# The inverse of a triangular block multiplied by the power plus the identity, evacuated bank by bank, with one weight block rounded a doubling later

## The chip, the cores and the metric

The kernel runs on one core of one Trainium2 chip. The metric is the device time of one execution in microseconds. A profiled execution also has a span, from its first to its last instruction.

## What is computed

One decoder layer for a prompt of 512 tokens and 8 single-token samples: two token mixers on one projection, cross-attention, and a SwiGLU feed-forward. The change is in the first mixer, an RWKV-7 recurrence with 8 heads of size 64:

```python
def step(S, inp):
    r_t, w_t, k_t, v_t, a_t, b_t = inp
    sa = jnp.einsum("bhij,bhj->bhi", S, a_t)
    S = S * w_t[:, :, None, :] + sa[..., None] * b_t[:, :, None, :] + v_t[..., None] * k_t[:, :, None, :]
    y = jnp.einsum("bhij,bhj->bhi", S, r_t)
    return S, y
```

The kernel doesn't run this token by token. It cuts the prompt into 8 chunks of 64 tokens and solves each chunk as a triangular system. With A the strictly triangular 64x64 matrix of a chunk and head, it needs the inverse of (I - A), which is the finite product (I + A)(I + A^2)(I + A^4)...(I + A^32).

## The kernel before

**Layout.** The 8 heads are worked in 4 pairs (`NP`); a pair's two heads stand in the lower and upper 64 partitions. Within a pair, the 8 chunks go in two halves, q = 0 and 1, of four chunks each. The list `STEPS` has, for each name in gram_b, gram_k, gram_a, tok, akv, dbl0 to dbl5, apply, pw, h, one step for each half; they are followed by the chain over chunks and by y. For a half, `big` holds AT (the power of A, transposed), XI (the running inverse) and PW (the power), 64 columns each and side by side.

**One doubling.** TensorE (`step`, called from `lockstep`) runs small 64x64 f32 matmuls in quarters of the array. For each of two rounds i there are groups of four matmuls. In dbl1 to dbl3 they are: the new AT (64 columns), then AT against XI and PW together (128 columns), then the identity `stack_id` against XI, added into the XI columns, which turns A X into X + A X. dbl4 has no new PW, dbl5 neither a new power. The half's results lie in two PSUM banks, `base` and `base + 1`. VectorE copies the first bank and ScalarE the second into `big`, at the same time.

**Order.** The order on each engine is written out by hand. TensorE goes step by step, both halves of a name and then `LOCK_FILL` slices of the large dense matmuls (L552; a slice is 6 matmuls of 128x260): one slice behind dbl0, dbl2, dbl5 and apply, two behind the others. A step waits for the evacuation of the same half's step before:

```python
upto = k - 1 if k < N_LOCKSTEP else k
pe.wait_ge(step_v, emptied("v", p, upto))
```

`emptied` counts how often an engine has raised `step_v` or `step_a` by a given step. VectorE puts the taps of the causal convolution (L2849, one pass over 512 tokens each) between its evacuations, as many as `TAP_FILL` says: 3, 3, 2 and 2 behind the steps of tok and akv, one behind each step of dbl0 to dbl2 and the first of dbl3, two behind the second of dbl3, none behind dbl4. ScalarE, at the three steps k in `LOCK_END` (second half of tok, of dbl3, of h), takes a finished dense block out (`tile_out` L2011 and L2014, or `gate_b_out`) and then rounds the raw weights of a later block with `split_hi` (L592). GpSimd makes the low part of these weights from that (L1000), and then SyncE may load the next raw block into the slot.

**Lines of the profile.** L1164: every small matmul. L2870: VectorE's dbl0 copy; L2873: its copies of dbl1 to dbl5. L2046, L2048 and L2051: ScalarE's copies of akv, of dbl0 and of dbl1 to dbl5. L2053: apply. L2882: VectorE's step pw. L2857: VectorE's add in the chain. L2866 and L2868: VectorE's masked products of gram_a.

Of the kernel before, what the change touches and what calls it, by code (L numbers as in the profile page):

```python
# [5 lines left out]
ALU = mybir.AluOpType  # L6
ACT = mybir.ActivationFunctionType
AX = mybir.AxisListType

P = 128  # L10
# [92 lines left out]
for _k in range(N_LOCKSTEP):  # L103
    if sum(LOCK_FILL[:_k + 1]) % KT == 0 and LOCK_FILL[_k]:
        LOCK_END[_k] = sum(LOCK_FILL[:_k + 1]) // KT - 1
assert sum(LOCK_FILL) == 3 * KT and sorted(LOCK_END.values()) == [0, 1, 2]


# [28 lines left out]
        return (self.ahead if at[1] < MIX_AHEAD else self.rest)[at]  # L137


def emptied(engine, pair, upto):  # L140

    per_pair = sum(engine in e for _, _, e in STEPS)
    return pair * per_pair + sum(engine in e for _, _, e in STEPS[:upto])


def hybrid_step_kernel(nc, A, O):
# [78 lines left out]
    bh_fm = buf("bh_fm", [P, NC, HS])  # L225
    kh_fm = tmp2[:, 0:T].rearrange("p (c n) -> p c n", n=HS)
    v_chunks = xs[:, 2, 0:T].rearrange("p (c n) -> p c n", n=HS)


    AT, XI, PW, RB, BH, AR, AKV = (slice(HS * j, HS * (j + 1)) for j in range(7))  # L230
# [565 lines left out]
    with nc.Block() as block:  # L796
# [268 lines left out]
        def _(pe):  # L1065
# [106 lines left out]
            def step(p, k):  # L1172
# [33 lines left out]
                if name in ("gram_b", "gram_k"):  # L1206
                    for c, n, i, odd, h in four:
                        lhsT = bi[fm(h), c, 0, :] if name == "gram_b" else kt_fm[fm(h), c, :]
                        mm = small(region(rows(h, odd, False), i, h, 0, 2 * HS), lhsT, ar[fm(h), c, :, :])
                elif name == "gram_a":  # L1210
                    for c, n, i, odd, h in four:
                        mm = small(region(rows(h, odd, False), i, h, 0, HS), ar[fm(h), c, 0, :], bi[fm(h), c, 0, :])
                elif name == "tok":

                    def turns():
                        for i in range(2):
                            at = slice(4 * q + 2 * i, 4 * q + 2 * i + 2)
                            for j, by_chunk in enumerate((kh_fm, v_chunks, bh_fm)):
                                for h in range(2):
                                    mm = tr(ps[:, base + h, 4 * HS * i + HS * j:4 * HS * i + HS * (j + 1)],  # L1220
                                            by_chunk[fm(h), at, :].rearrange("p c n -> p (c n)"), stack_id[fm(h), :])
                        return mm

                    def quarters():
                        for c, n, i, odd, h in four:
                            mm = small(region(rows(h, odd, True), i, h, 3 * HS, 4 * HS), ar[fm(h), c, 0, :], stack_id[fm(h), :])
                        return mm


                    for part in (turns, quarters) if q else (quarters, turns):  # L1230
                        mm = part()
                elif name == "akv":
                    for c, n, i, odd, h in four:
                        r, to = rows(h, odd, False), rows(h, odd, True)
                        mm = small(region(to, i, h, 0, HS), g2[r, n, 0:HS], kv_tok[r, n, HS:2 * HS])
                elif name == "dbl0":
                    for c, n, i, odd, h in four:
                        r, j = rows(h, odd, False), 2 * i + h
                        small(ps[r, base, HS * j:HS * (j + 1)], big[r, n, AT], big[r, n, PW])
                        mm = small(ps[r, base + 1, HS * j:HS * (j + 1)], big[r, n, PW], big[r, n, AT])  # L1240
                elif name.startswith("dbl"):
                    d = int(name[3:])
                    for i in range(2):
                        some = [(n, h, rows(h, odd, d % 2 == 0), rows(h, odd, d % 2 == 1)) for _, n, _, odd, h in four[4 * i:4 * i + 4]]
                        if d < 5:
                            for n, h, r, to in some:
                                small(region(to, i, h, 0, HS), big[r, n, PW], big[r, n, AT])
                        for n, h, r, to in some:
                            width = 1 if d >= 4 else 2
                            small(region(to, i, h, HS, HS * (1 + width)), big[r, n, AT], big[r, n, HS:HS * (1 + width)],  # L1250
                                  stop=False)
                        for n, h, r, to in some:
                            mm = small(region(to, i, h, HS, 2 * HS), stack_id[r, :], big[r, n, XI], start=False)
                elif name == "apply":
                    for c, n, i, odd, h in four:
                        r, to = rows(h, odd, True), rows(h, odd, False)
                        mm = small(region(to, i, h, 0, 2 * HS), big[r, n, XI], big[r, n, 5 * HS:7 * HS])
                elif name == "pw":

                    for c, n, i, odd, h in four:  # L1260
                        r = rows(h, odd, False)
                        mm = small(region(fm(h), i, odd, 0, 2 * HS), big[r, n, AR], big[r, n, 3 * HS:5 * HS])
                elif name == "h":
                    for i in range(2):
                        for m in range(2):
                            for c, n, _, odd, h in four[4 * i:4 * i + 4]:
                                r = rows(h, odd, False)
                                lhsT, rhs = (kv_tok[r, n, 0:HS], kv_tok[r, n, HS:2 * HS]) if m else (big[r, n, BH], big[r, n, AKV])
                                mm = small(region(fm(h), i, odd, 0, HS), lhsT, rhs, start=(m == 0), stop=(m == 1))
                elif name == "y":  # L1270


                    def out(c, h, apart):
                        return ps[fm(h), 5, HS * (c // 2):HS * (c // 2 + 1)] if apart else ps[fm(h), 4, HS * c:HS * (c + 1)]

                    def inner(c, h, m):
                        r, n, apart = rows(h, c % 2, False), c - c % 2 + h, c % 2 != h
                        lhsT, rhs = (big[r, n, AKV], big[r, n, RB]) if m else (kv_tok[r, n, HS:2 * HS], g2[r, n, HS:2 * HS])
                        return small(out(c, h, apart), lhsT, rhs, start=(m == 0 and (apart or c + h == 0)), stop=(m == 1))

                    for c0 in range(0, NC, 2):
                        for j in range(2):
                            for h in range(2):
                                c = c0 + (j if h else 1 - j)
                                if c + h:
                                    small(out(c, h, False), s_all[fm(h), c, :], wg[fm(h), c, 0:HS], stop=(c % 2 != h))
                        for m in range(2):
                            for c in (c0, c0 + 1):
                                for h in range(2):
                                    mm = inner(c, h, m)  # L1290
# [656 lines left out]
        def _(act):  # L1947
# [86 lines left out]
            def step_out(p, k):  # L2034
# [10 lines left out]
                elif name == "akv":  # L2045
                    ins = go(pairs(big[:, cs, AKV]), both(base, 0, HS), ACT.Copy)  # L2046
                elif name == "dbl0":
                    ins = go(big[:, cs, AT], ps[:, base + 1, 0:4 * HS].rearrange("p (c n) -> p c n", c=4), ACT.Copy)  # L2048
                elif name.startswith("dbl"):
                    a, b = {"dbl4": (0, 2 * HS), "dbl5": (HS, 2 * HS)}.get(name, (0, 3 * HS))  # L2050
                    ins = go(big[:, odds, a:b], ps[:, base + 1, :].rearrange("p (i n) -> p i n", i=2)[:, :, a:b], ACT.Copy)  # L2051
                elif name == "apply":
                    ins = go(pairs(big[:, cs, 5 * HS:7 * HS]), both(base, 0, 2 * HS), ACT.Copy)  # L2053
                elif name == "h":
# [67 lines left out]
            for p in range(NP):  # L2122
                b0 = first_block(p)
                for k in range(N_LOCKSTEP):
                    step_out(p, k)
                    if k in LOCK_END and p < NP - 1:
                        j = LOCK_END[k]
                        tile_out(b0 + 4 + j, j, NP * j + p + 1)
                        split_hi(b0 + 6 + j)
                    if k in LOCK_END and p == NP - 1:  # L2130
                        gate_b_out(LOCK_END[k])
                        split_hi(B_GB + LOCK_END[k] + 2)
                if p < NP - 1:
                    prepare(p + 1)

# [619 lines left out]
        def _(dve):  # L2755
# [95 lines left out]
            def step_out(p, k):  # L2851
# [15 lines left out]
                    m = mask_t[:, 0, :].unsqueeze(1).unsqueeze(1).to_broadcast([P, 2, 2, HS])  # L2867
                    ins = tt(pairs(big[:, cs, AT]), both(base, 0, HS), m, ALU.mult)  # L2868
                elif name == "dbl0":
                    ins = V.tensor_copy(big[:, cs, PW], ps[:, base, 0:4 * HS].rearrange("p (c n) -> p c n", c=4))  # L2870
                elif name.startswith("dbl"):
                    a, b = {"dbl4": (0, 2 * HS), "dbl5": (HS, 2 * HS)}.get(name, (0, 3 * HS))
                    ins = V.tensor_copy(big[:, 4 * q:4 * q + 4:2, a:b],  # L2873
                                        ps[:, base, :].rearrange("p (i n) -> p i n", i=2)[:, :, a:b])
                elif name == "y":
                    dve.wait_ge(step_a, emptied("a", p, N_STEPS))
                    for h in range(2):
# [667 lines left out]
```

## Time and profile before

| | |
|---|---|
| median of 3 runs | 1056.07 us (1055.29 to 1059.67) |
| the profiled execution | 1058.24 us |
| its span | 1056.5 us |
| TensorE busy | 1041.1 us, 99% of the span |
| VectorE busy | 680.1 us, 64% |
| ScalarE busy | 503.3 us, 48% |
| GpSimd busy | 356.3 us, 34% |
| mean granted TensorE clock | 0.998 of full speed |

An engine that is busy for its whole span sets the time; an engine with idle time sets it only where another waits for it. The head pairs' steps lie between about 73 and 350 us.

### The profile page before, as it was taken

The page shows a single profiled execution, that of the slowest core. Times are in us where ns is not written, and L with a number is a line of the kernel's source. Part 1 is how long each engine was busy: PE and PEld are TensorE (multiplying, and loading weights), DVE is VectorE, ACT ScalarE, POOL GpSimd, SP SyncE. Part 2 cuts the span into 40 slices and gives each one's busy share as a digit, 9 for nine tenths or more (in the row PEclk, how much of TensorE's full clock was granted, in tenths as well). Part 3 has the DMA queues.
Part 4 walks back from the last instruction along what each step waited for, and adds up shares of the span by engine and source line. Part 5 has one row for each costly group of instructions (what it writes and reads, how often), then busy time and mean ns, then how long its engine had stood idle before and what let it go on. Part 6 is the DMA issues. An engine that isn't in the chain of part 4 may idle for free.

```text
span 1056.5 us, 26383 instructions
## 1 busy us (share of the span) xinstructions
PE 1041.1 (99%) x11199; PEld 981.1 (93%) x11199; DVE 680.1 (64%) x1184; ACT 503.3 (48%) x927; POOL 356.3 (34%) x194
## 2 busy tenths in 40 slices
PE   8999999999999999999999999999999999999998
PEld 8998899998998998899999868989999999999998
DVE  5488788787875666785571691657999989500003
ACT  6453533443434566635462543654666665522232
POOL 4431221321321410255232201353544544444450
PEclk9999999999999999999999999999999999999999
DMA  7321221220223343655154874413334334433222
GB/s 228 89 73 42 61 62 44 61 79 24 61 63 101 113 120 121 200 179 178 53 209 143 266 276 140 145 71 112 104 97 121 104 98 120 159 114 103 81 63 82
DMA packets 164061, 120.44 MB, mean 114 GB/s; under 512 B 5336, under 2 KB 153066, under 8 KB 163433
## 3 DMA queue, kind: packets, MB, share of 16 engines
q1 hardware_dynamic: 159979, 108.08, 33.1%
q10 hardware_dynamic: 3974, 10.80, 3.0%
q8 instruction: 83, 1.36, 0.5%
q14 instruction: 25, 0.20, 0.1%
HBM read 111.04 MB, written 8.30 MB: 113 GB/s over the span
## 4 chain that ended last, share of the span: by engine, by line
PE 84%; DVE 9%; ACT 2%; DMA 2%; issue 2%; POOL 0%; DVEq 0%; SPq 0%; ACTq 0%
PE ps L552 36%; PE ps L1808 15%; PE ps L1164 12%; PE ps L534 10%; PE ps L1875 3%; PE ps L574 2%; DVE conv_y L2849 2%; DVE cache L3285 1%; DMA q_bc<-q_scratch 1%; PE ps L1111 1%; DVE ps L3198 1%; PE ps L600 0%; DMA x_tok<-in_x_prompt_dram 0%; PE ps L1101 0%; DMA w_raw<-in_w_gate_up_dram 0%
## 5 line engine op out<-in xcount | busy, mean ns | idle before, releaser
L1000 POOL TENSOR_TENSOR w_lo<-w_raw,w_hi 128x1024 fp32r<-128x1024 f32 (+2 forms) x83 | 193.4, 2334 | 410.8 <-ACT w_hi L592 358.6
L552 PE MATMUL ps<-h_hi,w_hi 128*128 128x260 f32 x748 | 161.8, 298 | 0.9 <-DVE gate_b L3140 0.6
L552 PE MATMUL ps<-h_hi,w_lo 128*128 128x260 f32 x748 | 150.2, 282 | 0.0
L552 PE MATMUL ps<-h_lo,w_hi 128*128 128x260 f32 x748 | 150.2, 282 | 0.0
L592 ACT ACTIVATE w_hi<-w_raw 128x1024 fp32r<-128x1024 f32 (+2 forms) x95 | 91.2, 965 | 73.0 <-PE ps L552 62.1
L552 PEld LDWEIGHTS ps<-h_hi,w_hi 128*128 128x128 f32 x748 | 115.3, 188 | 10.5 <-issue 4.5
L552 PEld LDWEIGHTS ps<-h_lo,w_hi 128*128 128x128 f32 x748 | 115.1, 188 | 0.0
L552 PEld LDWEIGHTS ps<-h_hi,w_lo 128*128 128x128 f32 x748 | 115.1, 188 | 0.0
L2849 DVE SCALAR_TENSOR_TENSOR conv_y<-glu,prm,conv_y 128x512 f32<-128x512 f32 x120 | 104.0, 867 | 2.5
L3183 DVE TENSOR_TENSOR sq_acc<-sq_acc,sq_tmp 128x264 f32<-128x264 f32 (+2 forms) x35 | 28.6, 817 | 114.6 <-ACT sq_tmp L2708 76.0
L1051 POOL TENSOR_TENSOR w_lo<-w_raw,w_hi 128x512 fp32r<-128x512 f32 x36 | 51.6, 1435 | 98.5 <-ACT w_hi L2591 98.5
L1164 PE MATMUL ps<-big 64*64 64x128 f32 (+1 forms) x1920 | 65.4, 240 | 1.7 <-DVE big L2870 1.0
L1000 POOL TENSOR_TENSOR wx_lo<-w_raw,wx_hi 128x1024 fp32r<-128x1024 f32 x12 | 28.7, 2396 | 100.4 <-ACT wx_hi L592 100.4
L1164 PEld LDWEIGHTS ps<-big 64*64 64x64 f32 x1920 | 51.1, 134 | 7.6 <-DVE big L2870 1.5
L552 PE MATMUL ps<-f_hi,w_hi 128*128 128x260 f32 x264 | 53.2, 283 | 0.3 <-DVE ps L3423 0.3
L552 PE MATMUL ps<-f_lo,w_hi 128*128 128x260 f32 x264 | 53.1, 283 | 0.0
L552 PE MATMUL ps<-f_hi,w_lo 128*128 128x260 f32 x264 | 53.1, 283 | 0.0
L552 PEld LDWEIGHTS ps<-f_hi,w_hi 128*128 128x128 f32 x264 | 40.7, 188 | 0.5 <-issue 0.5
L1808 PE MATMUL ps<-t_lo,w_hi 128*128 128x260 f32 x144 | 40.8, 283 | 0.0
L1808 PE MATMUL ps<-h_lo,w_hi 128*128 128x260 f32 x144 | 40.7, 283 | 0.0
L552 PEld LDWEIGHTS ps<-f_hi,w_lo 128*128 128x128 f32 x264 | 40.7, 188 | 0.0
L1808 PE MATMUL ps<-h_hi,w_hi 128*128 128x260 f32 x144 | 40.6, 282 | 0.0
(569 smaller groups left out, 3073.1 us busy)
## 6 DMA issues: line engine op xcount, KB each, us to landing
w_raw<-in_w_gate_up_dram SPq DMA_DIRECT2D x44, 512.0 KB, 4.6
w_raw<-in_w_in_dram SPq DMA_DIRECT2D x38, 512.0 KB, 3.7
cache<-in_cache_mem_k_dram SPq DMA_DIRECT2D x16, 512.0 KB, 6.3
w_raw<-in_w_down_dram SPq DMA_DIRECT2D x16, 512.0 KB, 3.5
cache<-in_cache_mem_v_dram SPq DMA_DIRECT2D x14, 512.0 KB, 7.0
w_raw<-in_w_k_dram SPq DMA_DIRECT2D x8, 512.0 KB, 3.7
w_raw<-in_w_v_dram SPq DMA_DIRECT2D x8, 512.0 KB, 3.7
w_raw<-in_w_out_dram SPq DMA_DIRECT2D x8, 512.0 KB, 3.8
```

The lines of the kernel that those rows point to most:

```text
L534: mm = nc.tensor.matmul(ps[:, 2 * (b % 2) + h, 0:TOK_N[t][h]], w[:, k, :], x[:, k, TOK[t][h]], start=(k == 0 and n == 0), stop=(k == KT - ...
L552: mm = nc.tensor.matmul(ps[:, 2 * s + a, 0:width], w[:, k, :], x[:, x0 + k, a * width:(a + 1) * width], start=(first and k == 0 and n == 0 ...
L574: mm = nc.tensor.matmul(ps[:, 2 * a + m, :], x[:, k, P * m:P * (m + 1)], wide_rows(w)[:, kk, :], start=(k == 0 and n == 0), stop=(k == KT ...
L592: nc.scalar.activation(weights(b)[0][:, 0:kts], w_raw[:, b % RAW_SLOTS, 0:kts], ACT.Copy).then_inc(w_hi_ready, 1)
L1000: pool.tensor_tensor(lo[:, 0:kts], w_raw[:, b % RAW_SLOTS, 0:kts], hi[:, 0:kts].bitcast(F32), ALU.subtract).then_inc(w_lo_ready, 1)
L1051: pool.tensor_tensor(lo, raw, hi.bitcast(F32), ALU.subtract).then_inc(pair_lo, 1)
L1111: nc.tensor.matmul(ps[:, 2 * b + h, 0:EARLY_N[h]], hi[:, k, :], x[:, k, EARLY[h]], start=(k == 0 and n == 0), stop=False)
L1164: return nc.tensor.matmul(out, lhsT, rhs, start=start, stop=stop)
L1808: mm = nc.tensor.matmul(out, w[:, k, :], x[:, k, :], start=(start and k == 0 and n == 0), stop=(k == KT // 2 - 1 and n == 2), skip_group_c ...
L1875: mm = nc.tensor.matmul(ps[:, 2 * (m % 2) + h, 0:TOK_N[2][h]], w[:, k, :], x[:, k0 + k, TOK[2][h]], start=(j == 0 and k == 0 and n == 0), ...
L2849: link_v(stt(conv_y[:, p, 0:T], src, w, conv_y[:, p, 0:T], ALU.mult, ALU.add))
L3183: ins = tt(sq_acc[:, cols], sq_acc[:, cols], sq_tmp[:, n % 2, cols], ALU.add)
```

## The change

In dbl1 to dbl5 the identity group is gone. VectorE adds the identity to the new power while it takes it out of PSUM, into a new view `at_one` (in a buffer, `tmp1`, that is free at that time), and TensorE multiplies XI by `at_one`. AT against PW becomes a group of its own, 64 wide, in dbl1 to dbl3. ScalarE now copies AT, XI and PW from both banks, and VectorE adds the identity to AT from both banks. The two take turns: VectorE bank 0 while ScalarE bank 1, then each the other one, with a semaphore for each turn. dbl0 swaps its two banks; VectorE makes `at_one`, ScalarE copies PW and, behind VectorE's add, AT. In dbl5 nothing but XI is left, and each engine copies one bank as before. In `LOCK_SPLIT` the `split_hi` that followed dbl3's second half moves behind dbl4's second half.

```diff
+LOCK_SPLIT = {k + 2 if STEPS[k][0] == "dbl3" else k: j for k, j in LOCK_END.items()}
...
+BY_BANK = ("dbl1", "dbl2", "dbl3", "dbl4")
+
+
 def emptied(engine, pair, upto):
 
-    per_pair = sum(engine in e for _, _, e in STEPS)
-    return pair * per_pair + sum(engine in e for _, _, e in STEPS[:upto])
+    done = [engine in e and 1 + (name in BY_BANK) for name, _, e in STEPS]
+    return pair * sum(done) + sum(done[:upto])
...
+    at_one = tmp1[:, 0:T].rearrange("p (c n) -> p c n", n=HS)
...
                 elif name == "dbl0":
                     for c, n, i, odd, h in four:
                         r, j = rows(h, odd, False), 2 * i + h
-                        small(ps[r, base, HS * j:HS * (j + 1)], big[r, n, AT], big[r, n, PW])
-                        mm = small(ps[r, base + 1, HS * j:HS * (j + 1)], big[r, n, PW], big[r, n, AT])
+                        small(ps[r, base, HS * j:HS * (j + 1)], big[r, n, PW], big[r, n, AT])
+                        mm = small(ps[r, base + 1, HS * j:HS * (j + 1)], big[r, n, AT], big[r, n, PW])
...
                         for n, h, r, to in some:
-                            width = 1 if d >= 4 else 2
-                            small(region(to, i, h, HS, HS * (1 + width)), big[r, n, AT], big[r, n, HS:HS * (1 + width)],
-                                  stop=False)
-                        for n, h, r, to in some:
-                            mm = small(region(to, i, h, HS, 2 * HS), stack_id[r, :], big[r, n, XI], start=False)
+                            mm = small(region(to, i, h, HS, 2 * HS), at_one[r, n, :], big[r, n, XI])
+                        if d < 4:
+                            for n, h, r, to in some:
+                                mm = small(region(to, i, h, 2 * HS, 3 * HS), big[r, n, AT], big[r, n, PW])
...
                 elif name == "dbl0":
-                    ins = go(big[:, cs, AT], ps[:, base + 1, 0:4 * HS].rearrange("p (c n) -> p c n", c=4), ACT.Copy)
+                    go(big[:, cs, PW], ps[:, base + 1, 0:4 * HS].rearrange("p (c n) -> p c n", c=4), ACT.Copy)
+                    act.wait_ge(step_v, emptied("v", p, k + 1))
+                    ins = go(big[:, cs, AT], ps[:, base, 0:4 * HS].rearrange("p (c n) -> p c n", c=4), ACT.Copy)
+                elif name == "dbl5":
+                    ins = go(big[:, odds, XI], ps[:, base + 1, :].rearrange("p (i n) -> p i n", i=2)[:, :, XI], ACT.Copy)
                 elif name.startswith("dbl"):
-                    a, b = {"dbl4": (0, 2 * HS), "dbl5": (HS, 2 * HS)}.get(name, (0, 3 * HS))
-                    ins = go(big[:, odds, a:b], ps[:, base + 1, :].rearrange("p (i n) -> p i n", i=2)[:, :, a:b], ACT.Copy)
+                    part = XI if name == "dbl4" else slice(0, 3 * HS)
+                    halves = [ps[:, base + h, :].rearrange("p (i n) -> p i n", i=2)[:, :, part] for h in range(2)]
+                    go(big[:, odds, part], halves[1], ACT.Copy).then_inc(step_a, 1)
+                    act.wait_ge(step_v, emptied("v", p, k) + 1)
+                    ins = go(big[:, 4 * q:4 * q + 4:2, part], halves[0], ACT.Copy)
...
                         tile_out(b0 + 4 + j, j, NP * j + p + 1)
-                        split_hi(b0 + 6 + j)
                     if k in LOCK_END and p == NP - 1:
                         gate_b_out(LOCK_END[k])
-                        split_hi(B_GB + LOCK_END[k] + 2)
+                    if k in LOCK_SPLIT:
+                        split_hi((b0 + 6 if p < NP - 1 else B_GB + 2) + LOCK_SPLIT[k])
...
                 elif name == "dbl0":
-                    ins = V.tensor_copy(big[:, cs, PW], ps[:, base, 0:4 * HS].rearrange("p (c n) -> p c n", c=4))
+                    ins = tt(at_one[:, cs], ps[:, base, 0:4 * HS].rearrange("p (c n) -> p c n", c=4),
+                             stack_id[:, :].unsqueeze(1).to_broadcast([P, 4, HS]), ALU.add)
+                elif name == "dbl5":
+                    ins = V.tensor_copy(big[:, 4 * q:4 * q + 4:2, XI],
+                                        ps[:, base, :].rearrange("p (i n) -> p i n", i=2)[:, :, XI])
                 elif name.startswith("dbl"):
-                    a, b = {"dbl4": (0, 2 * HS), "dbl5": (HS, 2 * HS)}.get(name, (0, 3 * HS))
-                    ins = V.tensor_copy(big[:, 4 * q:4 * q + 4:2, a:b],
-                                        ps[:, base, :].rearrange("p (i n) -> p i n", i=2)[:, :, a:b])
+                    one = stack_id[:, :].unsqueeze(1).to_broadcast([P, 2, HS])
+                    powers = [ps[:, base + h, :].rearrange("p (i n) -> p i n", i=2)[:, :, AT] for h in range(2)]
+                    tt(at_one[:, 4 * q:4 * q + 4:2], powers[0], one, ALU.add).then_inc(step_v, 1)
+                    dve.wait_ge(step_a, emptied("a", p, k) + 1)
+                    ins = tt(at_one[:, 4 * q + 1:4 * q + 4:2], powers[1], one, ALU.add)
```

## Rows read from the trace of the kernel before

**Rows 1.** The page: engine busy time, chain that ended last.
```profile
PE 1041.1 (99%) x11199; PEld 981.1 (93%) x11199; DVE 680.1 (64%) x1184; ACT 503.3 (48%) x927; POOL 356.3 (34%) x194
...
PE 84%; DVE 9%; ACT 2%; DMA 2%; issue 2%; POOL 0%; DVEq 0%; SPq 0%; ACTq 0%
PE ps L552 36%; PE ps L1808 15%; PE ps L1164 12%; PE ps L534 10%; PE ps L1875 3%; PE ps L574 2%; DVE conv_y L2849 2%; DVE cache L3285 1%; DMA q_bc<-q_scratch 1%; PE ps L1111 1%; DVE ps L3198 1%; PE ps L600 0%; DMA x_tok<-in_x_prompt_dram 0%; PE ps L1101 0%; DMA w_raw<-in_w_gate_up_dram 0%
```

**Rows 2.** Windows of pairs 0, 2, 3: length; PE, PEld, DVE, ACT, POOL busy; clock; DMA.
```profile
91.31:106.77 15.46, 15.46 (x496) 14.32 (x496) 11.81 (x22) 5.81 (x13) 2.38 (x1) 1.00 0.11 32
...
235.10:252.25 17.15, 16.21 (x497) 14.71 (x496) 11.80 (x22) 5.82 (x13) 2.39 (x1) 1.00 0.19 62
308.88:324.36 15.48, 15.48 (x497) 14.34 (x497) 11.80 (x22) 5.70 (x12) 2.39 (x1) 1.00 0.12 33
```

**Rows 3.** Timeline of TensorE in pair 2: start, us, what [idle before].
```profile
240.67 0.49 PE L1164 MATMUL ps<-big 64*64 64x64 f32 x11 [0.51 <-issue]
```

**Rows 4.** The chain in order of time, pair 0: start, us, what.
```profile
90.83 0.43 DVE big L2870
...
93.56 1.62 PE ps L552 x12
...
97.14 0.92 PE ps L552 x6
...
114.19 1.64 PE ps L1164 x11
```

**Rows 5.** Timeline of VectorE, dbl0 of pair 0.
```profile
90.83 0.42 DVE L2870 COPY big<-ps 128x256 f32<-128x256 f32 x1
...
91.95 0.42 DVE L2870 COPY big<-ps 128x256 f32<-128x256 f32 x1
```

**Rows 6.** Timeline of TensorE, dbl1 and dbl2 of pair 0.
```profile
91.31 0.56 PE L1164 MATMUL ps<-big 64*64 64x64 f32 x16 [0.80 <-DVE big L2870]
...
95.49 0.29 PE L1164 MATMUL ps<-big,stack_id 64*64 64x64 f32 x8
...
95.94 0.29 PE L1164 MATMUL ps<-big,stack_id 64*64 64x64 f32 x8
```

**Rows 7.** Timeline of TensorE, dbl4 and dbl5 of pair 0.
```profile
101.86 0.30 PE L1164 MATMUL ps<-big,stack_id 64*64 64x64 f32 x8
...
102.21 0.30 PE L1164 MATMUL ps<-big,stack_id 64*64 64x64 f32 x8
...
104.93 0.30 PE L1164 MATMUL ps<-big,stack_id 64*64 64x64 f32 x8
...
105.16 0.30 PE L1164 MATMUL ps<-big,stack_id 64*64 64x64 f32 x8
```

**Rows 8.** Timeline of ScalarE, dbl2 to dbl4 of pair 0.
```profile
96.31 0.49 ACT L2051 ACTIVATE big<-ps 128x384 f32<-128x384 f32 x1 [2.19 <-PE ps L1164]
...
102.44 1.04 ACT L592 ACTIVATE w_hi<-w_raw 128x1024 fp32r<-128x1024 f32 x1
103.38 0.64 ACT L2051 ACTIVATE big<-ps 128x256 f32<-128x256 f32 x2
```

**Rows 9.** VectorE's groups by form, 73 to 350 us: busy us, mean ns, idle.
```profile
L2873 DVE COPY big<-ps 128x384 f32<-128x384 f32 x24 | 13.4, 557 | 6.6 <-PE ps L1164 6.0
...
L2857 DVE TENSOR_TENSOR s_all<-ps,h_add 128x64 f32<-128x64 f32 x28 | 6.2, 223 | 23.9 <-PE ps L1164 23.8
...
L2868 DVE TENSOR_TENSOR big<-ps,mask_t 128x256 f32<-128x256 f32 x8 | 3.3, 417 | 0.0
...
L2873 DVE COPY big<-ps 128x128 f32<-128x128 f32 x8 | 2.3, 291 | 7.8 <-PE ps L1164 7.7
```

**Rows 10.** ScalarE's groups by form, 73 to 350 us.
```profile
L2048 ACT ACTIVATE big<-ps 128x256 f32<-128x256 f32 x8 | 3.1, 385 | 8.8 <-PE ps L1164 8.8
```

**Rows 11.** Timeline of GpSimd, dbl3 to dbl5 of pair 0.
```profile
103.55 2.38 POOL L1000 TENSOR_TENSOR w_lo<-w_raw,w_hi 128x1024 fp32r<-128x1024 f32 x1 [14.09 <-ACT w_hi L592]
```

**Rows 12.** Timeline of VectorE, step pw of pair 0.
```profile
109.52 0.42 DVE L2882 TENSOR_TENSOR wg<-ps,ar 128x256 f32<-128x256 f32 x1 [0.48 <-PE ps L1164]
```

## The prediction

> **What bounds the kernel now.** I read the page's first part and its chain: TensorE is busy 1041.1 us, 99% of the span; the chain that ended last is 84% TensorE, with 12 points of the span on the line of the small matmuls, L1164, and 2% DMA [rows 1]. So a matmul taken away is worth its time, if nobody makes TensorE wait in its place.
>
> Then the place of the change. Each of the four head pairs runs the doublings dbl1 to dbl5 once, and I cut a window for each from the first matmul of dbl1 to the first of apply: 15.46 (pairs 0 and 1 alike), 17.15 and 15.48 us, with TensorE busy throughout in all but pair 2's [rows 2]. That one is 1.69 us longer; its timeline has a hole of 0.51 us inside dbl2 that ends for nothing the trace shows ("issue") [rows 3]. VectorE is busy 11.8 us in each window, ScalarE 5.8 [rows 2]. The chain through pair 0 runs through VectorE's convolution taps up to dbl0 and is TensorE's alone from 91.31 on [rows 4]: VectorE copies dbl0 at 90.83 and 91.95 [rows 5], TensorE stands 0.80 us for the first of these [rows 6], and the rest is paced by TensorE, with the evacuations hidden behind the other half's matmuls and the dense slices. Behind the window it stays with TensorE, past 114.19 [rows 4]. The granted clock is 1.00 in all four windows [rows 2], the upper level, so no clock term enters.
>
> **What a matmul group costs.** One step is one half q of a pair: two chunk rounds (i), each with groups of four matmuls. A matmul leaves two records, so a round of three groups shows as x16 and x8, the x8 being the identity group. In dbl2 (groups 64, 128 and 64 wide) the x8 come at 95.49 and 95.94 [rows 6], a round every 0.45 us (0.445 over the four), a step 0.89. In dbl4, where all three groups are 64 wide, they come at 101.86 and 102.21 [rows 7]: 0.35, a step 0.70. In dbl5, two groups, at 104.93 and 105.16 [rows 7]: 0.235, a step 0.47, a group 0.117.
>
> **The change on TensorE.** dbl1 to dbl3 go from 64+128+64 to three groups of 64: the form of the old dbl4. Twelve rounds a pair x (0.445 - 0.35) = 1.14 us. dbl4 loses the identity group: 4 rounds x 0.117 = 0.47. dbl5 the same, 0.47. Together 2.08 us a pair, 8.3 us in all. dbl0 only swaps banks: nothing.
>
> **What it adds.** (a) ScalarE now copies both banks, one behind the other: 384 elements cost 0.49 us [rows 8], and one can start some 0.1 before the end of the one ahead (the two of 256 take 0.64 together [rows 8], one behind the other alone would be 0.37 each). (b) VectorE's copy of 384 (0.557) becomes two adds of 128. No row has that add; below it lies the add of 64, 0.223, and above it the masked product of 256, 0.417; I take 0.29, on the line between the two and the time of the copy of 128 (0.291) [rows 9]. 2 x 0.29 is as much as the 0.56 they replace. (c) Two handoffs a step: VectorE's second add waits for ScalarE's first copy, and ScalarE's second copy for VectorE's first add. Behind VectorE's wait stand the conv taps, which nobody needs before `pw`; behind ScalarE's, the other half's copy. A handoff in the trace: VectorE ends dbl0 at 91.25, TensorE starts at 91.31 [rows 5, 6], 0.06 us. (d) In dbl0 ScalarE's copy of AT (0.385, its own row of before [rows 10]) now comes behind VectorE's add, where it ran long before VectorE's copy. VectorE's adds there have the shape of the 0.417 product, against 0.42 for the copy: nothing.
>
> **The steps in pair 0, worked through.** From the last matmul's start of a step to its evacuation's start 0.31 us pass (dbl2's first step is issued from 95.11 to 96.00, ScalarE starts at 96.31 [rows 8]), from the last small group to the dense slices 0.17, and a dense fill takes 0.92 us (one slice) or 1.62 (two) [rows 4]. A conv tap holds VectorE 0.77 (90.83 to 91.95 less 0.35 for the copy [rows 5]). With these and the durations above I first reproduce the old sequence: apply comes out at 106.75, in the trace it is 106.77. Then the new one:
> - dbl0 half 0: VectorE done 91.25, ScalarE's AT 91.31 to 91.69, dbl1 starts 91.75 instead of 91.31: 0.44 lost. Half 1: VectorE 92.37, ScalarE 92.81, so dbl1's second step starts 92.85, 0.40 behind its free time (before: 0.21). Net another 0.20 lost.
> - dbl1 evacuated at 93.87 and 95.12; dbl2 starts 95.34 and 96.04. No wait.
> - dbl2 evacuated at 97.24 and 98.71, because VectorE's tap between the two halves holds up its first add of the second, and ScalarE's second copy waits for that add. dbl3 starts 97.83; its second step waits 0.24 (98.77).
> - dbl3 evacuated 99.88 and 101.20; dbl4 starts 101.26 and 101.73. No wait.
> - ScalarE takes the tile out to 102.3 and then dbl4, without the weight copy of 1.04 us ahead of it; done 102.93 and 103.47; dbl5 starts 103.99 and 104.23. No wait. If the weight copy had stayed ahead, dbl4's second half would come at 104.51 and dbl5's second step wait 0.34; the move saves that, and my sum has it.
> - apply starts at 105.55, its second step's input is there at 105.86, before it wants it. VectorE is through its taps at 108.0 and idle until pw.
>
> That is 106.75 - 105.55 = 1.20 us a pair: 2.08 less 0.64 at dbl0 and 0.24 at dbl3. Pairs 1 and 3 have the same windows to 0.02 us.
>
> **The moved weight copy.** It runs at about 103.5 instead of 102.44 [rows 8], so GpSimd's low part (2.38 us [rows 11]) ends near 107.0 instead of 105.9, and SyncE's next load, which waits for that, is issued 1.1 us later. GpSimd had been idle 14.09 us before it [rows 11], the block is wanted first behind chain step 1, which starts at 114.1 [rows 4] and the load is for a block four further on. Cover of 7 us for the first and more for the second; nothing.
>
> **The sum.** 4 x 1.20 = 4.8 us off. The profiled execution took 1058.24 us (1.7 around its span of 1056.5), so it would be 1053.4; the median of the runs shown is 1056.07, 2.2 lower, and that gives 1051.3. What comes behind the pairs is TensorE's chain, with 2% of transfers in it [rows 1], so the gain should be kept.
>
> **Rivals.**
> *All of it (14%).* TensorE gets its 8.3 us and no wait shows: 1047.8. For it: the third window's holes could move or cover the new waits, and 512 fewer records pass through the queue. Against it: the wait at dbl0 is already on the path, and ScalarE's copy stands directly behind it.
> *More waits (28%).* The add costs 0.42, its upper bound, or a handoff between ScalarE and VectorE 0.2. Walked through as above, apply comes at 105.85 or 106.25: gain 0.9 or 0.5 a pair, 3.6 or 2.0 us, so 1052.5 to 1054.1; both together end at 106.69, no change, 1056. For it: no row shows a ping-pong of these two engines within one step.
> *Evacuation takes over (8%), slower.* Place: dbl1 to dbl3, the two queues that wait for each other. TensorE asks for both halves every 2.5 us in dbl2 (0.70 + 0.70 + 0.17 + 0.92), and a tap and two handoffs stand in VectorE's queue for each half. With a handoff of 0.3 us the walk ends at 106.78, even: from there it decides. With 0.5, as long as a whole copy of 384, it ends at 108.59, 1.84 slower a pair, 7.4 in all: 1063.4. Against it: 0.06 measured [rows 5, 6], and ScalarE is idle 2.19 us before dbl2's copy [rows 8].
> The Trainium skill (TensorEngine Tiling (Array Packing), PSUM Bottleneck) speaks for this rival: small tiled matmuls get ahead of the evacuation, so both ScalarE and VectorE should be used for it; here one of them does all the big copies. By that rule the sum would end at this rival's 1063.4, by the rows at 1051.3; the rows show the idle time that the rule doesn't count, so I go with them.
>
> **The numbers.** Forecast 50%: 1051.3, by itself 1049.3 to 1053.3 (the add at 0.224 or 0.417, a handoff up to 0.15, issue holes of 1.7). With the first two rivals' bounds: 1047.0 to 1057.0. About 0.5% (5.3 us, below 1050.8 or above 1061.4) is what a measurement can tell from no change. The forecast lies just inside it: 45% of its share goes under 1050.8, with all of the first rival 37% faster. Slower: three quarters of the last rival (a handoff over 0.45), 6%. Same: 57%.
>
> **What would show it.** Rounds of 0.35 us in dbl1 to dbl3, two groups in dbl4, one in dbl5; the windows from dbl1 to apply at 13.8 us, beginning 0.44 us later behind VectorE's dbl0; a wait of TensorE on ScalarE's dbl0 copy, 0.4 us twice, and 0.2 to 0.3 before dbl3's second step; none elsewhere. Wrong if the adds take over 0.4, if a handoff takes over 0.15, if the tap backlog reaches `pw` (VectorE's idle 0.48 us ahead of it gone [rows 12]), or if later stages wait for transfers that used to be in time.

## The result and the profile after

The changed kernel takes 1061.07 us (median of 8 runs, 1059.71 to 1065.71), the kernel before 1056.93 in the runs beside it. The ratio is 1.0045, with an interval of 1.0033 to 1.0057: 4.8 us slower (4.1 by the two medians). I had forecast 4.8 us faster. The time is outside my range of 1047.0 to 1057.0, and the kernel is slower where I had it faster.

In the lines of the changed kernel, L1169 is every small matmul, L2860 a tap, L2881 VectorE's dbl0 add, L2889 and L2891 its first and second add of dbl1 to dbl4, L2884 its dbl5 copy, L2899 its step pw, L2054 ScalarE's dbl0 copy of AT, and L1005 GpSimd's subtraction. The runs below shift some of these numbers by a few lines.

The page of the changed kernel (busy time; the chain; the taps), where [rows 1] stand for the one before:
```profile
span 1059.2 us, 25943 instructions
...
PE 1034.5 (98%) x10943; PEld 972.5 (92%) x10943; DVE 686.8 (65%) x1216; ACT 518.4 (49%) x967; POOL 355.9 (34%) x194
...
PE 83%; DVE 12%; ACT 2%; issue 2%; DMA 1%; DVEq 0%; ACTq 0%
PE ps L557 34%; PE ps L1812 17%; PE ps L539 11%; PE ps L1169 10%; DVE conv_y L2860 5%; PE ps L1879 3%; PE ps L579 2%; DVE cache L3302 1%; PE ps L1116 1%; DVE ps L3215 1%; PE ps L605 0%; DMA x_tok<-in_x_prompt_dram 0%; DVE m_lo L641 0%; PE ps L1106 0%; DMA q_bc<-q_scratch 0%
...
L2860 DVE SCALAR_TENSOR_TENSOR conv_y<-glu,prm,conv_y 128x512 f32<-128x512 f32 x120 | 110.7, 922 | 2.5
```
TensorE is busy 6.6 us less, with 256 records fewer; the prediction had 8.3 us and 512. The small matmuls went from 12% of the chain to 10%, and the convolution taps from 2% to 5%. The taps are the same 120 instructions, but they are busy 110.7 us instead of 104.0: 6.7 us more, 1.7 for each pair.

The windows from dbl1 to the first apply, pairs 0 to 3 (columns as in [rows 2]):
```profile
91.15:104.97 13.82, 13.57 (x432) 12.34 (x432) 11.05 (x28) 9.26 (x23) 1.23 (x1) 1.00 0.07 22
163.54:177.98 14.44, 13.85 (x432) 12.47 (x432) 11.26 (x28) 9.28 (x23) 1.28 (x1) 1.00 0.12 33
236.51:251.88 15.37, 14.10 (x433) 12.70 (x433) 11.47 (x28) 9.25 (x23) 1.42 (x1) 1.00 0.20 64
310.48:325.60 15.12, 13.52 (x433) 12.37 (x433) 11.11 (x28) 9.21 (x22) 1.37 (x1) 1.00 0.08 24
```
Pair 0 takes 13.82 us, as forecast (13.8). The others take 0.6 to 1.6 us more; TensorE stands in them for holes that end for nothing the trace shows ("issue"): 0.34 us in pair 1, 1.08 in pair 2, 1.41 in pair 3. In pair 0 the loss isn't in the window that I had cut; it begins where the window ends. TensorE in pair 0, apply and pw:
```profile
104.97 0.67 PE L1169 MATMUL ps<-big 64*64 64x128 f32 x16
107.03 0.67 PE L1169 MATMUL ps<-big 64*64 64x128 f32 x16 [1.39 <-DVE big L2884]
...
108.54 1.10 PE L1169 MATMUL ps<-big 64*64 64x128 f32 x32
```
The first half of apply runs, the second stands 1.39 us for VectorE's dbl5 copy. VectorE at that time:
```profile
103.97 0.29 DVE L2884 COPY big<-ps 128x128 f32<-128x128 f32 x1 [1.16 <-PE ps L1169]
104.18 2.47 DVE L2860 SCALAR_TENSOR_TENSOR conv_y<-glu,prm,conv_y 128x512 f32<-128x512 f32 x1
106.68 0.29 DVE L2884 COPY big<-ps 128x128 f32<-128x128 f32 x1
106.89 2.32 DVE L2860 SCALAR_TENSOR_TENSOR conv_y<-glu,prm,conv_y 128x512 f32<-128x512 f32 x3
```
One tap, between the two copies of dbl5, takes 2.47 us; the three behind it take 2.32 together. GpSimd at that time, which answers to [rows 11]:
```profile
103.74 2.37 POOL L1005 TENSOR_TENSOR w_lo<-w_raw,w_hi 128x1024 fp32r<-128x1024 f32 x1 [14.95 <-ACT w_hi L597]
```
GpSimd subtracts until 106.11, and the tap ends 0.54 later. The waits of TensorE on big and tmp, whole run (us in total, times, longest):
```profile
PE ps L1169 <- DVE big L2884: 5.2, 4, 1.4
PE ps L1169 <- ACT big L2054: 3.6, 8, 1.3
PE ps L1169 <- issue: 1.6, 4, 0.6
```
The first is new: four times 1.3, one for each pair. The second is dbl0, as forecast. The third counts the holes ahead of small matmuls alone; the longest, of 1.21 us in pair 3, stands ahead of a dense slice.

To see the whole I take for each pair the time from VectorE's first dbl0 instruction to the first matmul of pw. Before: 90.83 to 108.72, 17.89 us, and with the other pairs 17.89, 19.57 and 17.90, in sum 73.25. After: 18.38, 18.95, 19.76 and 19.54, in sum 76.63: 3.4 more. The spans differ by 2.7, since the part ahead of dbl0 was 0.7 shorter in this execution. The rest of the kernel took the same time: 730.2 us from pair 3's pw to the end in both.

The trace of before, whose taps ahead of dbl0 the prediction takes as a plain chain, tells the same story. Its chain ahead of dbl0, pair 0:
```profile
86.50 0.76 DVE conv_y L2849
87.26 0.02 issue
87.29 2.73 DVE conv_y L2849
90.02 0.03 issue
90.05 0.76 DVE conv_y L2849
```
One tap of 2.73 us among taps of 0.76. GpSimd's previous subtraction ran from 86.61 to 89.46, and this tap ended 0.56 behind it. Such a tap stands ahead of dbl0 in all four pairs of both kernels, and no run here moved it. TensorE's waits for VectorE's dbl0 copy in the kernel before, 0.80 us in pair 0 and 0.18 in pair 3, stand behind it.

### The profile page after: what moved, and what is told of

It is laid out like the page before. It is cut to its first block, busy times and chain, and to the rows that moved or that the text cites. A ratio compares the mean times of both kernels' runs of the same rounds, so it can differ in the third digit from the quotient of the medians.

```text
span 1059.2 us, 25943 instructions
## 1 busy us (share of the span) xinstructions
PE 1034.5 (98%) x10943; PEld 972.5 (92%) x10943; DVE 686.8 (65%) x1216; ACT 518.4 (49%) x967; POOL 355.9 (34%) x194
## 4 chain that ended last, share of the span: by engine, by line
PE 83%; DVE 12%; ACT 2%; issue 2%; DMA 1%; DVEq 0%; ACTq 0%
PE ps L557 34%; PE ps L1812 17%; PE ps L539 11%; PE ps L1169 10%; DVE conv_y L2860 5%; PE ps L1879 3%; PE ps L579 2%; DVE cache L3302 1%; PE ps L1116 1%; DVE ps L3215 1%; PE ps L605 0%; DMA x_tok<-in_x_prompt_dram 0%; DVE m_lo L641 0%; PE ps L1106 0%; DMA q_bc<-q_scratch 0%
## 5 line engine op out<-in xcount | busy, mean ns | idle before, releaser
L1005 POOL TENSOR_TENSOR w_lo<-w_raw,w_hi 128x1024 fp32r<-128x1024 f32 (+2 forms) x83 | 193.7, 2337 | 413.5 <-ACT w_hi L597 361.3
L2860 DVE SCALAR_TENSOR_TENSOR conv_y<-glu,prm,conv_y 128x512 f32<-128x512 f32 x120 | 110.7, 922 | 2.5
L1169 PE MATMUL ps<-big 64*64 64x64 f32 (+1 forms) x1664 | 58.1, 232 | 10.2 <-DVE big L2884 5.2
L1169 PEld LDWEIGHTS ps<-big 64*64 64x64 f32 x1664 | 48.3, 134 | 16.9 <-DVE big L2884 6.2
L1005 POOL TENSOR_TENSOR wx_lo<-w_raw,wx_hi 128x1024 fp32r<-128x1024 f32 x12 | 28.7, 2395 | 100.1 <-ACT wx_hi L597 100.1
```

Of the source, the lines that this page charges most:

```text
L1005: pool.tensor_tensor(lo[:, 0:kts], w_raw[:, b % RAW_SLOTS, 0:kts], hi[:, 0:kts].bitcast(F32), ALU.subtract).then_inc(w_lo_ready, 1)
L1169: return nc.tensor.matmul(out, lhsT, rhs, start=start, stop=stop)
L2860: link_v(stt(conv_y[:, p, 0:T], src, w, conv_y[:, p, 0:T], ALU.mult, ALU.add))
```

## The experiments

All were timed against the kernel before in the same job. The theories: **P**, a tap that runs beside GpSimd's subtraction is held until that is over, and the moved rounding put the subtraction onto a tap that dbl5's second copy stands behind; **T**, the loss is in the turns between VectorE and ScalarE; **H**, it is in TensorE's holes that end for nothing the trace shows.

**1. GpSimd's work cut in that place.** The low part of four blocks is left stale, so this kernel leaves out part of the computation.
```diff
-            split_lows(2, B_K)
+            for b in range(2, B_K):
+                if b in (12, 19, 26, 33):
...
+                    pool.tensor_tensor(lo[:, 0:1], w_raw[:, b % RAW_SLOTS, 0:1], hi[:, 0:1].bitcast(F32),
+                                       ALU.subtract).then_inc(w_lo_ready, 1)
+                else:
+                    split_lo(b)
```


> The changed kernel, with GpSimd's low part of the moved block (one per pair, four in all) cut from 1024 columns to 128; the low weights of those four blocks are left stale, which leaves out part of the computation, and the GpSimd loop over blocks is written out. Theory P (the convolution tap behind dbl5's first half runs beside GpSimd's subtraction and is held until that ends): the tap falls from 2.47 to about 0.77 us, TensorE's wait for VectorE's dbl5 copy (1.3 us, four times) goes, the kernel is 5 to 6 us faster than the changed one, near 1055.5. Theory T (the loss is in the turns between VectorE and ScalarE in dbl0 to dbl4): no change, within 1 us of the changed kernel. Theory H (the loss is TensorE's holes without a releaser): the tap's length may change but the time stays within 1 us.

Measured: 1054.41 us, ratio 0.9984 (0.9972 to 0.9996). The changed kernel's ratio is 0.61% or 6.4 us above that. VectorE and GpSimd in pair 0:
```profile
104.31 0.29 DVE L2891 COPY big<-ps 128x128 f32<-128x128 f32 x1 [1.14 <-PE ps L1176]
104.52 0.74 DVE L2867 SCALAR_TENSOR_TENSOR conv_y<-glu,prm,conv_y 128x512 f32<-128x512 f32 x1
105.30 0.29 DVE L2891 COPY big<-ps 128x128 f32<-128x128 f32 x1
```
```profile
104.10 0.46 POOL L1036 TENSOR_TENSOR w_lo<-w_raw,w_hi 128x128 fp32r<-128x128 f32 x1 [14.94 <-ACT w_hi L597]
```
The same tap takes 0.74 us, and TensorE no longer waits for dbl5. Pair 0 takes 16.74 us from dbl0 to pw, where the walk of the prediction gives 16.69 (17.89 - 1.20). P holds. T cannot explain the loss: the turns are still there, and so are TensorE's 3.6 us of waits on dbl0. Nor can H: pair 0 has no hole in either trace and is 1.6 us shorter, and pair 2 has the same two holes (0.44 and 0.64 us) in both and is 1.5 us shorter; four times the mean of these is 6.2, near the 6.4 timed. In pairs 1 and 3 the holes do differ between the two traces (0.34 and 1.41 us there, 0 and 0.15 here), so these two pairs say less.

**2. The tap taken out of the way.** The numbers are the taps behind dbl3's second half and behind each half of dbl4 and dbl5; the tap goes from behind dbl5's first half to behind dbl4's second (not its first, as the text below says):
```diff
-(2, 0, 0, 1, 1) + (1, 1, 0, 4, 1, 0)
+(2, 0, 1, 0, 1) + (1, 1, 0, 4, 1, 0)
```


> The changed kernel with one tap per pair moved from behind dbl5's first half to behind dbl4's first half, ahead of GpSimd's start. All work is done. Theory P: nothing that dbl5's second half waits for stands behind a held tap any more; TensorE's wait of 1.3 us goes, a later tap is held instead (2.4 us, behind dbl5's second half), with VectorE just in time for pw; 4 to 6 us faster than the changed kernel, 1055 to 1057. Theory T or H: within 1 us of the changed kernel.

Measured: 1055.45 us, ratio 0.9991 (0.9981 to 1.0001), 5.7 us under the changed kernel with all the work done. VectorE in pair 0:
```profile
104.08 0.49 DVE L2884 COPY big<-ps 128x128 f32<-128x128 f32 x2 [0.57 <-PE ps L1169]
104.49 3.79 DVE L2860 SCALAR_TENSOR_TENSOR conv_y<-glu,prm,conv_y 128x512 f32<-128x512 f32 x3
108.31 0.42 DVE L2899 TENSOR_TENSOR wg<-ps,ar 128x256 f32<-128x256 f32 x1
```
The hold is still there (three taps in 3.79 us instead of 2.3), but now behind both copies. It isn't free: VectorE reaches pw at 108.31 without an idle time, and TensorE waits for it in h, 0.31 us in pair 0 and 0.14 to 0.27 in the others.

**3. The rounding back where it was.**
```diff
-LOCK_SPLIT = {k + 2 if STEPS[k][0] == "dbl3" else k: j for k, j in LOCK_END.items()}
+LOCK_SPLIT = dict(LOCK_END)
```


> The changed kernel with the weight rounding back behind dbl3's second half, so that GpSimd starts about 1 us earlier, at 102.7 in pair 0, and ends near 105.1. Theory P: the tap behind dbl5's first half is held for 0.6 to 0.9 us in place of 1.7, TensorE's wait falls to 0.4, but dbl5 waits about 0.3 for ScalarE's dbl4 copies; 3 to 4 us faster than the changed kernel, about 1057.5, level with the kernel before. Theory T: the later copies of dbl4 make it slower than the changed kernel, by 1 us or more.

Measured: 1055.53 us, ratio 0.9994 (0.9982 to 1.0006), 5.4 us under the changed kernel, more than expected. The trace tells why, and which instructions are held:
```profile
102.58 0.29 DVE L2891 TENSOR_TENSOR tmp<-ps,stack_id 128x128 f32<-128x128 f32 x1 [0.80 <-ACT big L2060]
102.79 0.28 DVE L2889 TENSOR_TENSOR tmp<-ps,stack_id 128x128 f32<-128x128 f32 x1
102.99 0.28 DVE L2891 TENSOR_TENSOR tmp<-ps,stack_id 128x128 f32<-128x128 f32 x1
103.73 0.29 DVE L2884 COPY big<-ps 128x128 f32<-128x128 f32 x1 [0.46 <-PE ps L1169]
103.94 1.46 DVE L2860 SCALAR_TENSOR_TENSOR conv_y<-glu,prm,conv_y 128x512 f32<-128x512 f32 x1
```
```profile
102.47 2.39 POOL L1005 TENSOR_TENSOR w_lo<-w_raw,w_hi 128x1024 fp32r<-128x1024 f32 x1 [13.89 <-ACT w_hi L597]
```
GpSimd runs from 102.47 to 104.86. Three adds with one input in PSUM and a PSUM copy run inside that time at their usual 0.28 to 0.29 us. The tap, whose two tensors are both in SBUF, is held until 105.40. The early place puts the subtraction over instructions that it doesn't hold, and it costs a tap only 0.7 us. TensorE's wait there is 0.28 us instead of 1.39; for ScalarE's dbl4 copies, which I had feared, it doesn't wait.

**4. The kernel before with the rounding moved, nothing else.**
```diff
-                        split_hi(b0 + 6 + j)
...
+                    if k in LOCK_SPLIT:
+                        split_hi((b0 + 6 if p < NP - 1 else B_GB + 2) + LOCK_SPLIT[k])
```


> The kernel before with nothing but the weight rounding moved behind dbl4's second half. Theory P: GpSimd's subtraction starts near 104.4 in pair 0 and ends near 106.8, the tap at 105.73 is held for 0.8 us, dbl5's second copy and the taps to pw come later by as much; 1 to 3 us slower than before, 1058 to 1060. Theory T and H: no change or slightly faster, since ScalarE reaches its dbl4 copies earlier.

Measured: 1059.56 us, ratio 1.0031 (1.0012 to 1.005): 3.3 us slower. VectorE in pair 0, with GpSimd busy from 104.04 to 106.42:
```profile
104.88 0.29 DVE L2874 COPY big<-ps 128x128 f32<-128x128 f32 x1 [1.83 <-PE ps L1165]
105.09 1.87 DVE L2850 SCALAR_TENSOR_TENSOR conv_y<-glu,prm,conv_y 128x512 f32<-128x512 f32 x1
107.00 0.29 DVE L2874 COPY big<-ps 128x128 f32<-128x128 f32 x1
```
The tap takes 1.87 us, and TensorE waits 0.54 for the copy behind it, in each pair. The moved rounding alone makes the kernel slower. Combined with the faster matmuls it is worse (1.7 us a tap), since the subtraction keeps its place behind ScalarE's copies while dbl5 comes earlier: the tap starts 0.44 us into the subtraction there, 1.05 here.

**5. dbl0's copies first** (on top of experiment 2).
```diff
-                    act.wait_ge(step_v, emptied("v", p, k + 1))
...
+                    dve.wait_ge(step_a, emptied("a", p, k + 1))
                     ins = tt(at_one[:, cs],
```


> The tap-early version with dbl0's turns the other way round: ScalarE copies PW and AT at once, ahead of VectorE's add, which is late by its taps anyhow. If the wait before dbl1 (0.4 us at its first step, and 0.2 more at its second) comes from ScalarE standing behind VectorE, dbl1's two steps start 0.4 us earlier and the kernel is 1.5 to 2 us faster than tap-early, near 1053.8. If the wait is VectorE's lateness alone, no change.

Measured: 1054.54 us, ratio 0.9975 (0.9961 to 0.999), against 0.9991 for experiment 2: 1.7 us, which by the two intervals alone isn't clear of noise. The traces are clear: TensorE's eight waits for ScalarE (3.6 us) are gone, those left before dbl1 (1.5 us, five times) are for VectorE's add behind its taps, and dbl1 starts 0.5 us behind VectorE's first dbl0 instruction instead of 1.0, in each pair. So the dbl0 term of the prediction was real and is avoidable.

**6. Two more taps placed** (on top of 5; the third that the text below counts is the one of experiment 2). The tap between dbl0's halves goes behind the second, and one from behind apply to behind pw.
```diff
-(3, 3, 2, 2) + (1,) * 7 + (2, 0, 1, 0, 1) + (1, 1, 0, 4, 1, 0)
+(3, 3, 2, 2) + (0, 2) + (1,) * 5 + (2, 0, 1, 0, 1) + (1, 0, 0, 5, 1, 0)
```


> As the run before, with three more taps moved: the one between dbl0's halves behind the second, and one from behind apply to behind pw. All work is done. Theory P and the walk: dbl1's second step no longer waits (0.4 us a pair), VectorE reaches pw and h in time (0.5 us a pair given back); 3 us faster than tap-early with the copy first, about 1051, clear of the kernel before. Against: the tap moved behind pw delays the chain's first add, and then nothing is won.

Measured: 1052.97 us (1051.69 to 1053.49), ratio 0.9954 (0.9938 to 0.997). All the work is done, and it is 4.9 us faster than the kernel before and some 9.6 faster than the changed one. VectorE in pair 0:
```profile
104.00 2.83 DVE L2859 SCALAR_TENSOR_TENSOR conv_y<-glu,prm,conv_y 128x512 f32<-128x512 f32 x2
107.29 0.42 DVE L2899 TENSOR_TENSOR wg<-ps,ar 128x256 f32<-128x256 f32 x1 [0.46 <-PE ps L1169]
```
A tap is still held, but VectorE is idle again before pw, so it costs nothing. Of the 3 us expected over experiment 5, 1.6 to 2.2 came (by the medians and by the ratios); the slowest of its ten runs, 1053.49, is below all but three of the twelve of experiment 5.

**7. dbl0's copies first, rounding at its old place.** The edits of 3 and 5.

> The split-back version with dbl0's copies first. 1.5 to 2 us faster than split-back, near 1054, below the kernel before.

Measured: 1054.39 us, ratio 0.9974 (0.996 to 0.9989), level with experiment 5 and 2.1 us under experiment 3: the two ways around the hold are worth the same.

**8. The kernel before, profiled again.**

> The kernel before, unchanged, profiled once more. If the hole of 1.69 us in pair 2 belongs to the program, it stands there again at the same place; if it comes and goes, the window is 15.5 us like the others, and the kernel before is usually faster than its first profile said, which takes 1.7 us off what the changed kernel can win in the timed runs.

Measured: span 1054.2 us, 1055.95 in all. TensorE in pair 2:
```profile
243.10 0.45 PE L1164 MATMUL ps<-big 64*64 64x64 f32 x10 [0.29 <-issue]
```
Neither of my two cases: a hole is there, but shorter, and in another place (9.2 us behind dbl0; the first was 6.0 behind it). By VectorE's dbl0 to pw the pair takes 18.59 us instead of 19.57. So the first profile had 1.0 us that the program doesn't always lose, and the sum over the four pairs is 72.3 in this execution, not 73.25. The changed kernel's 76.63 is 4.3 above that, near the 4.8 of the timed runs. This is one execution.

## Why the prediction was wrong

**The step that failed** is "The moved weight copy". I wrote of a later subtraction on GpSimd: "Cover of 7 us for the first and more for the second; nothing." I had asked who waits for its result, and when it frees its slot, and both are right: nobody waited. I had not asked what it holds up while it runs. In the kernel before, it fell on the steps without taps [rows 11 and the tap counts of dbl4], where VectorE ran PSUM copies and stood idle. A tap started only 0.20 us before its end, at 105.73, and took its usual 0.75. The move laid it over a tap that dbl5's second copy stands behind. In place of "nothing" the trace has TensorE waiting 1.39, 1.34, 1.22 and 1.26 us for that copy, 5.2 us in all. Shown by four runs: cutting the subtraction gives back 6.4 us, taking the tap away 5.7, putting the rounding back 5.4, and moving the rounding alone costs the old kernel 3.3.

The Trainium skill has this rule (SBUF — State Buffer, SBUF: two separate sides): VectorE and GpSimd share one pair of SBUF ports, which is locked for a whole instruction, and a VectorE instruction with two SBUF inputs and a GpSimd instruction that reads SBUF shut each other out. The traces agree: the taps with two SBUF inputs are held (1.46 to 2.73 us), the adds and copies out of PSUM are not (0.28 to 0.29). This rule spoke against moving the rounding, and the prediction doesn't weigh it.

**What held.** The matmul groups: rounds of 0.35 us, the groups of dbl4 and dbl5 gone (dbl4 from its first matmul to its dense slices takes 1.09 us instead of 1.55, dbl5 0.62 instead of 1.09), and the window of 13.8 us in pair 0, though in no other pair. The 512 records of the first rival should be 256: dbl1 to dbl3 lose a group and gain one. The add of 128, taken at 0.29: 0.290 and 0.288. The waits on dbl0's copy: 1.29 us where 0.80 + 0.44 was forecast, and dbl1's second step 1.12 behind its first where the walk has 1.10. The wait of dbl3's second step on the turns, forecast at 0.24: its first x8 group comes at 98.36, 0.60 behind the one ahead of it (97.76) where a round is 0.35, so 0.25. The whole walk, from dbl0 to pw, is 0.05 us off in pair 0 of experiment 1, where GpSimd doesn't interfere; pair 3 is 0.2 off, pairs 1 and 2 are 0.6 and 1.6.

**The rivals.** "More waits" and "Evacuation takes over" rest on a handoff of 0.2 or 0.3 us between ScalarE and VectorE; where one waited for the other, 0.03 us passed, and neither rival happened. The one handoff that I had too short is from ScalarE to TensorE, 0.14 us instead of 0.06 (timelines of the two engines, pair 0 of the changed kernel):
```profile
90.62 0.38 ACT L2054 ACTIVATE big<-ps 128x256 f32<-128x256 f32 x1 [2.41 <-DVE tmp L2881]
...
91.15 0.34 PE L1169 MATMUL ps<-big 64*64 64x64 f32 x8 [1.29 <-ACT big L2054]
```
 The result went to the slower side, by 4.8 us, but not by the mechanism of the slower rival: the Trainium skill's rule that both engines should do the evacuation (TensorEngine Tiling (Array Packing), PSUM Bottleneck) didn't decide here, since ScalarE's extra copies fitted into its idle time but for dbl0 and the 0.25 us at dbl3. I had given no chance at all to the cause that ruled. Of the four things that I named as making the prediction wrong, "if the tap backlog reaches `pw`" came nearest: VectorE's idle 0.48 us ahead of it is down to 0.14. The backlog came from one held tap, and pw itself wasn't late; the cost was at apply.

**The size that is left.** The walk promised 4.8 us off and 4.8 more were measured: 9.6 between them, of which the hold makes 6.4. Experiment 1, without the hold, shows 1.7 off (0.4 to 3.0 by its interval). Its four pairs sum to 69.2 us against 72.3 to 73.25 before, 3.1 to 4.1 less, and 4 x 16.69 = 66.8 promised. Of the missing 2.4, 1.2 stand in the trace as holes of TensorE that nothing releases, 1.1 of them in pair 2; the other 1.2, half of it in pair 1, the trace doesn't show as holes. TensorE has fewer instructions after the change, but not fewer holes: over the four pairs, holes of 0.1 us and more make 0 to 0.9 us in the three profiles with the old matmuls and 0.4 to 2.8 in the seven with the new ones, each of a single execution. Whether the new order makes them, no run tells. Why they stand where they stand stays open, and so does the rest, 1.4 us or more, between the sum of the windows and the timed runs of experiment 1.

## What to carry to other kernels

When an instruction is moved on an engine off the path, ask not only who needs its result but what it locks while it runs, and look for neighbours in the trace whose time isn't their usual one. A group whose mean lies well above its common time can have such a neighbour: in the kernel before, the taps' mean is 867 ns where a single one takes 740 to 760, since seven of the 120 are held for 2.7 to 2.9 us. If a saving doesn't arrive, look just behind the window in which it was forecast; in pair 0 the window was right to 0.02 us, and the cost lay in the next step. And a hand-made order is worth walking through again after a change: four edits to places of copies and taps turned 4.8 us slower into 4.9 us faster.

## What the runs showed of the hardware

- A VectorE instruction of 0.74 us with two inputs in SBUF, started while GpSimd subtracts in SBUF, ends 0.54 to 0.56 us behind GpSimd's end, whenever it started: 2.47 us (104.18, GpSimd to 106.11), 2.73 (87.29, to 89.46), 1.46 (103.94, to 104.86), 1.87 (105.09, to 106.42). One that starts 0.20 us before GpSimd's end (105.73, to 105.93) ends 0.55 behind it too, and that is its usual 0.75.
- The hold goes both ways: where GpSimd starts with no tap running it takes 2.37 to 2.39 us (103.74, 102.47, 104.04); the one that starts at 86.61, inside the tap from 86.50 to 87.26, takes 2.85 and ends 2.2 behind that tap.
- From the end of the instruction waited for to the start of the one that waits there pass 0.03 us between ScalarE and VectorE, 0.05 from VectorE to TensorE, and 0.14 from ScalarE to TensorE (all eight waits on dbl0's copy).
- TensorE has holes of 0.15 to 1.2 us in or right behind runs of small matmuls that nothing in the trace releases. They differ between two executions of one program (pair 2 of the kernel before, 19.57 and 18.59 us).
